# An encoder layer on eight cores: the norm factor of each token is applied to the products instead of to their input

## The edit

- The root is no longer applied to x. `hT_hi` and `hT_lo` are made of x times the channel weights alone, tile by tile as x lands, in between the squares; the steps `h` are gone. `dn` 0 begins between them. The first weight unit and the parameters are loaded between the x tiles.
- For each `dn` product VectorE multiplies both banks by `x_rs` into `dn_raw` in SBUF and frees the banks; ScalarE's middle tap (one of 544 columns instead of two of 270) and VectorE's four other taps (four instead of eight) read that copy.
- `w_ba` is scaled by the channel weights on VectorE ahead of `bap`, and VectorE takes its result out with `x_rs` (before, ScalarE copied it).
- A small product `krs` brings `x_rs` to the tokens' partitions, and ScalarE takes the attention keys and values (`akv`) out with it as a scale.
- GpSimd builds `hown_tok` as (hi + lo) x `x_rs` instead of a copy of x.

```diff
 
-    order = [("xsq", k) for k in range(KT)] + [("ss",), ("rs",), ("h", 0)]
     first, second = pieces("dn", 0), pieces("dn", 1)
-    for k in range(KT):
-        order += ([("h", k + 1)] if k + 1 < KT else []) + [("split", k), first[k]] + (second[k - LAG:k - LAG + 1] if k >= LAG else [])
-    order += second[KT - LAG:] + [("hown",), ("hkey",)]
+    order = sum(([("xsq", k), ("split", k)] for k in range(4)), []) + first[0:2]
+    order += [("xsq", 4), ("split", 4), first[2], ("xsq", 5), ("split", 5), first[3], ("xsq", 6), ("split", 6), first[4], ("xsq", 7), ("split", 7)]
+    order += [("ss",), first[5], first[6], ("rs",), first[7]] + second + [("hown",), ("hkey",)]
     natural = [("nat", 0, t) for t in range(TILES)]
-    beside = {1: [("bias_a",), ("bap",)], 2: [("baT",)], 3: [("gates_s",)], 4: [("gates_a",)], 5: natural, 6: [("dnnorm", 0)]}
+    beside = {1: [("bias_a",), ("bap",)], 2: [("krs",), ("baT",)], 3: [("gates_s",)], 4: [("gates_a",)], 5: natural, 6: [("dnnorm", 0)]}
     for c in range(1, 8):
...
 
-FIRST_SPLITS = [ORDER.index(st) for st in (("h", 0), ("split", 1), ("split", 5))]
+FIRST_SPLITS = [ORDER.index(st) for st in (("split", 1), ("ss",), ("rs",))]
 for NUMBER, (_, BEFORE, _) in HI_PLACE.items():
...
             ident = CONST_COLS["sums"][0]
-            for k in range(KT):
-                sync.dma_start(xT[:, k, :], W["xs"][k]).then_inc(x_in[k], 16)
+            sync.dma_start(xT[:, 0, :], W["xs"][0]).then_inc(x_in[0], 16)
             sync.dma_start(par[:], W["params"]).then_inc(params_in, 16)
...
             done = min(RAW_N, n_units)
-            for u in range(3):
+            for k in range(1, KT):
+                if k == 2:
+                    load_unit(0)
+                sync.dma_start(xT[:, k, :], W["xs"][k]).then_inc(x_in[k], 16)
+            for u in range(1, 3):
                 load_unit(u)
...
                     for b in range(2):
-                        last = mm(db[(fs + b) % D_N][:, 0:BANK_W], ones[:], x_squares[:, k, b * BANK_W:(b + 1) * BANK_W], start=k == 0, stop=k == KT - 1)
+                        last = mm(db[(fs + b) % D_N][:, 0:BANK_W], ones[:], dns[:, k, b * BANK_W:(b + 1) * BANK_W], start=k == 0, stop=k == KT - 1)
                     if k == KT - 1:
...
                     banks = [d_claim(f + b) for b in range(2)]
-                    pe.wait_ge(ba_in, 16)
+                    pe.wait_ge(ba_scaled, 1)
                     for k in range(0, KT, 4):
...
                     last.then_inc(d_full, 2)
+                elif kind == "krs":
+                    bank = d_claim(f)
+                    pe.wait_ge(rs_made, 1)
+                    for n, j in enumerate((6, 1)):
+                        for side in range(2):
+                            c0 = piece_column(j + side) + HALO
+                            mm(bank[CHUNK * side:CHUNK * side + CHUNK, 2 * n:2 * n + 1], x_rs[:, c0:c0 + CHUNK], const("ident", cols=(0, 1)), start=True, stop=True)
+                    last = mm(bank[0:T, 1:2], x_rs[:, HALO:HALO + T], const("ident", cols=(0, 1)), start=True, stop=True)
+                    last.then_inc(d_full, 1)
                 elif kind == "baT":
...
 
-                fc = G_FIRST[("dn", c)]
-                for b in range(2):
-                    act.wait_ge(g_free[(fc + b) % G_N], (fc + b) // G_N + 1)
+                act.wait_ge(dn_conv, c + 1)
                 src = dnc[:, c % 3, :]
...
                     for b in range(2):
-                        bank = g_filled(fg + b)
-                        activation(dnc[:, c % 3, b * BANK_W:b * BANK_W + CONV_W], bank[:, HALO:HALO + CONV_W], ACT.Identity, scale=wcol).then_inc(tap_made, 1)
+                        act.wait_ge(g_free[(fg + b) % G_N], (fg + b) // G_N + 1)
+                    activation(dnc[:, c % 3, 0:XW - 2 * HALO], dn_raw[:, c % 2, HALO:XW - HALO], ACT.Identity, scale=wcol).then_inc(tap_made, 1)
                     if c:
...
                 elif kind == "akv":
+                    fk = D_FIRST[("krs",)]
+                    act.wait_ge(d_free[fk % D_N], fk // D_N + 1)
                     for b, (_, n) in enumerate(KEY_GROUPS):
-                        g_done(copy(akv_n[0:n, b, :], g_filled(fg + b)[0:n, 0:2 * ATTN_KV]), fg + b)
+                        g_done(activation(akv_n[0:n, b, :], g_filled(fg + b)[0:n, 0:2 * ATTN_KV], ACT.Identity, scale=st_x[0:n, b:b + 1]), fg + b)
                 elif kind == "dq":
...
                             act.wait_ge(x_squared, k)
-                        activation(x_squares[:, k, :], xT[:, k, :], ACT.Square).then_inc(x_squared, 1)
+                        activation(dns[:, k, 0:XW], xT[:, k, :], ACT.Square).then_inc(x_squared, 1)
                 elif kind == "rs":
...
                 elif kind == "split":
-                    act.wait_ge(h_scaled, a[0] + 1)
-                    copy(hT_hi[:, a[0], :], xT[:, a[0], :]).then_inc(h_high, 1)
+                    if a[0] == 0:
+                        act.wait_ge(params_in, 16)
+                    act.wait_ge(x_in[a[0]], 16)
+                    activation(hT_hi[:, a[0], :], xT[:, a[0], :], ACT.Identity, scale=param("mix", a[0])).then_inc(h_high, 1)
+                elif kind == "krs":
+                    free(copy(st_x[:, 0:3], filled(f)[:, 0:3]), f)
                 elif kind == "mxn":
...
                     free(copy(bT[0:AH, :], filled(f)[0:AH, 0:BIAS_N]), f)
-                elif kind == "bap":
-                    banks = [filled(f + b) for b in range(2)]
-                    copy(baT[:, 0:P].rearrange("p (h n) -> p h n", h=2), runs_of(banks[0], HALO, HALF, 2))
-                    free(copy(compact(baT, 1, 3), runs_of(banks[0], piece_column(1) + HALO, PIECE, 3)), f)
-                    free(copy(compact(baT, 4, 4), runs_of(banks[1], piece_column(4) + HALO - BANK_W, PIECE, 4)), f + 1)
                 elif kind == "qcT":
...
                     c = key[1]
-                    runs = [(b, dnc[:, c % 3, b * BANK_W:b * BANK_W + CONV_W], CONV_W) for b in range(2)]
-                    dve.wait_ge(tap_made, 2 * c + 2)
+                    for b in range(2):
+                        cols = slice(b * BANK_W, (b + 1) * BANK_W)
+                        ins = v.tensor_tensor(dn_raw[:, c % 2, cols], g_filled(fg + b)[:, 0:BANK_W], x_rs[:, cols], ALU.mult)
+                        ins.then_inc(g_free[(fg + b) % G_N], 1)
+                    n = XW - 2 * HALO
+                    y = dnc[:, c % 3, 0:n]
+                    dve.wait_ge(tap_made, c + 1)
                     for j in (0, 1, 3, 4):
-                        for b, y, n in runs:
-                            ins = v.scalar_tensor_tensor(y, g_filled(fg + b)[:, j:j + n], param("conv", j * 12 + (c + 4) % 12), y, ALU.mult, ALU.add)
-                            if j == 4:
-                                ins.then_inc(g_free[(fg + b) % G_N], 1)
+                        ins = v.scalar_tensor_tensor(y, dn_raw[:, c % 2, j:j + n], param("conv", j * 12 + (c + 4) % 12), y, ALU.mult, ALU.add)
                         if j < 4:
                             link(ins)
+                    ins.then_inc(dn_conv, 1)
                 elif kind == "by":
...
                         dve.wait_ge(x_squared, k)
-                        v.tensor_tensor(x_squares[:, k, :], xT[:, k, :], xT[:, k, :], ALU.mult).then_inc(x_squared, 1)
+                        v.tensor_tensor(dns[:, k, 0:XW], xT[:, k, :], xT[:, k, :], ALU.mult).then_inc(x_squared, 1)
                 elif kind == "ss":
...
                         ins = v.reciprocal(half, half)
-                    link(ins)
-                    dve.wait_ge(params_in, 16)
-                elif kind == "h":
-                    k = a[0]
-                    v.scalar_tensor_tensor(xT[:, k, :], xT[:, k, :], param("mix", k), x_rs[:], ALU.mult, ALU.mult).then_inc(h_scaled, 1)
+                    ins.then_inc(rs_made, 1)
+                    dve.wait_ge(rs_made, 1)
+                elif kind == "bap":
+                    dve.wait_ge(ba_in, 16)
+                    v.tensor_tensor(w_ba[:], w_ba[:], wide(param("mix", 0, KT), 4 * DH), ALU.mult).then_inc(ba_scaled, 1)
+                    banks = [filled(f + b) for b in range(2)]
+                    v.tensor_tensor(baT[:, 0:P].rearrange("p (h n) -> p h n", h=2), runs_of(banks[0], HALO, HALF, 2), runs_of(x_rs, HALO, HALF, 2), ALU.mult)
+                    c1, c4 = piece_column(1) + HALO, piece_column(4) + HALO
+                    free(v.tensor_tensor(compact(baT, 1, 3), runs_of(banks[0], c1, PIECE, 3), runs_of(x_rs, c1, PIECE, 3), ALU.mult), f)
+                    free(v.tensor_tensor(compact(baT, 4, 4), runs_of(banks[1], c4 - BANK_W, PIECE, 4), runs_of(x_rs, c4, PIECE, 4), ALU.mult), f + 1)
                 elif kind == "split":
...
                     dve.wait_ge(h_high, k + 1)
-                    v.tensor_tensor(hT_lo[:, k, :], xT[:, k, :], hT_hi[:, k, :].bitcast(F), ALU.subtract).then_inc(h_split, 1)
```

(25 more changed lines are left out.)

## What the kernel has to compute

```python
def rmsnorm(x, g):
    y = x32 * lax.rsqrt(jnp.mean(x32 * x32, axis=-1, keepdims=True) + EPS)
    return (y * g.astype(jnp.float32)).astype(x.dtype)
...
h = rmsnorm(x, norm_mix_g[l])
aq, ak, av, dq, dk, dv, dz, db, da, mq, gates = _split(h @ w_in[l], IN_SPLITS)
...
qkv = jax.nn.silu(dwconv_centred(jnp.concatenate([dq, dk, dv], axis=-1), conv_w))   # 5 taps over positions
```

## The kernel as it stood

| what | value |
|---|---|
| time, median of 3 runs (lowest to highest) | 533.61 us (532.37 to 534.32) |
| profiled execution, its own time / span of the slowest core | 528.58 us / 526.8 us |
| TensorE matmul busy | 454.6 us (86%) |
| VectorE (DVE) / ScalarE (ACT) / GpSimd (POOL) busy | 236.4 / 161.3 / 130.7 us |
| share of the chain that ended last: PE, DVE, DMA | 76%, 9%, 2% |
| last squares of x begin (timeline) | 12.33 us |
| TensorE's sum of squares done, first `dn` matmul begins (timeline) | 14.4 us, 22.41 us |
| DMA rate from 10 to 20 us | 321 GB/s |

### Its profile

The page is one execution under the profiler, slowest core; times in us unless marked ns, Lnnn a source line. Parts: engine busy times, 40 slices in busy tenths (PEclk is TensorE's granted clock), DMA queues, the critical chain, the costliest instruction groups (busy, mean ns, idle before and its releaser), DMA issues.

```text
span 526.8 us, 19601 instructions; the slowest of 8 cores (517.7 to 526.8 us)
## 1 busy us (share of the span) xinstructions
PE 454.6 (86%) x8798; PEld 345.4 (66%) x8798; DVE 236.4 (45%) x553; ACT 161.3 (31%) x376; POOL 130.7 (25%) x202
## 2 busy tenths in 40 slices
PE   6399988678799799859889897998889899999996
PEld 5289987447687577647658575665657567767641
DVE  2877489336437557512394841322235212332330
ACT  3345564563244142322332320000101124333220
POOL 1041031424832922474470550002001000000000
PEclk9799989899989999979899997978977999999999
DMA  7943212705103322230400449446683999999840
GB/s 221 332 136 96 81 40 81 233 8 164 41 18 117 115 82 81 82 93 4 130 35 2 163 142 302 163 119 244 208 314 111 368 315 328 327 327 347 273 177 21
DMA packets 24334, 84.85 MB, mean 161 GB/s; under 512 B 2723, under 2 KB 3899, under 8 KB 24123
## 3 DMA queue, kind: packets, MB, share of 16 engines
q1 hardware_dynamic: 24251, 83.59, 48.4%
HBM read 83.05 MB, written 0.27 MB: 158 GB/s over the span
## 4 chain that ended last, share of the span: by engine, by line
PE 76%; DVE 9%; issue 8%; ACT 4%; DMA 2%; POOL 1%; DVEq 0%; POOLq 0%; ACTq 0%
PE g_bank L860 19%; PE g_bank L856 9%; PE g_bank L910 6%; PE g_bank L867 4%; PE d_bank L1010 3%; PE g_bank L921 3%; PE d_bank L980 3%; PE d_bank L827 2%; PE d_bank L841 2%; PE d_bank L1023 2%; PE d_bank L1028 2%; PE d_bank L1162 2%; PE g_bank L916 2%; PE d_bank L1048 2%; PE d_bank L1094 1%
## 5 line engine op out<-in xcount | busy, mean ns | idle before, releaser
L2168 POOL TENSOR_TENSOR nm<-nn,cst 128x256 f32<-128x256 f32 x72 | 48.7, 677 | 64.6 <-PE d_bank L982 44.1
L1942 DVE TENSOR_TENSOR yx<-yx,d_bank 128x512 f32<-128x512 f32 x48 | 31.1, 684 | 45.7 <-PE d_bank L1023 44.5
L1588 ACT COPY wx<-d_bank 128x256 f32<-128x256 f32 x48 | 15.5, 375 | 75.4 <-PE d_bank L982 75.3
L910 PE MATMUL g_bank<-hT_hi,w_hi 128*128 128x274 f32 x128 | 28.0, 301 | 11.5 <-DVE hT_lo L1766 10.0
L1701 DVE SCALAR_TENSOR_TENSOR dnc<-g_bank,par,dnc 128x270 f32<-128x270 f32 x64 | 28.8, 493 | 15.4 <-ACT dnc L1407 14.6
L860 PE MATMUL g_bank<-raw,hown_tok 128*32 128x256 f32 x464 | 33.8, 399 | 2.2 <-issue 2.2
L980 PE MATMUL d_bank<-yx,nm 64*64 64x64 f32 x480 | 22.6, 237 | 14.7 <-issue 12.9
L980 PEld LDWEIGHTS d_bank<-yx,nm 64*64 64x64 f32 x480 | 18.4, 146 | 24.3 <-issue 22.5
L1638 DVE TENSOR_TENSOR w_lo<-raw,w_hi 128x1024 fp32r<-128x1024 f32 x18 | 22.4, 1250 | 22.3 <-ACT w_hi L1361 22.3
L2041 DVE SCALAR_TENSOR_TENSOR u_c<-d_bank,par,u_c 128x64 f32<-128x64 f32 x44 | 9.5, 277 | 48.5 <-ACT u_c L1612 48.5
L910 PEld LDWEIGHTS g_bank<-hT_hi,w_hi 128*128 128x128 f32 x128 | 20.6, 194 | 13.4 <-issue 11.7
(11 more groups left out here) (410 smaller groups left out, 1103.4 us busy)
## 6 DMA issues: line engine op xcount, KB each, us to landing
raw<-in_stream SPq DMA_DIRECT2D x76, 512.0 KB, 5.4
raw_more<-in_stream SPq DMA_DIRECT2D x35, 512.0 KB, 7.6
raw_late<-in_stream SPq DMA_DIRECT2D x21, 512.0 KB, 8.0
raw_chain<-in_stream SPq DMA_DIRECT2D x12, 512.0 KB, 8.3
xT<-in_xs SPq DMA_DIRECT2D x8, 274.0 KB, 6.6
cst<-in_consts SPq DMA_DIRECT2D x1, 1777.0 KB, 17.4
mx<-in_mem SPq DMA_DIRECT2D x1, 1024.0 KB, 9.9
bias<-bias_rows SPq DMA_DIRECT2D x1, 664.1 KB
```

The lines of the kernel that those rows point to most:

```text
L910: last = mm(banks[b][:, 0:BANK_W], w[:, k, :], x_[:, kt, b * BANK_W:(b + 1) * BANK_W], start=start, stop=stop)
L1942: free(v.tensor_tensor(y, y, filled(f)[:, :], ALU.subtract), f)
L2168: say(g_.tensor_tensor(nm[:, b, l % 2], nn[:, b], four(pair_mask(l)), ALU.mult), nm_made)
```

## Expected

VectorE was taken to bound the start and TensorE the rest: `dn` 2 at 38 to 38.5 instead of 41.82 us, 1.5 to 2 us lost to half clock, 1.6 us of waits removed, leaving about 3 us: 530.6 us, range 527 to 534.

## On the chip

Change in run time: +2.0%.

The changed kernel takes 542.92 us (median of 4 runs, 541.12 to 544.14) against 532.99 us before (median of 4, 530.29 to 534.32): the ratio is 1.0201, with a 95% interval of 1.0147 to 1.0255. It is slower by about 10 us. Some executions, here and in the experiments, run in a slower state with a lower granted clock on some cores: medians are over all runs of a kernel, ratios and intervals over the runs outside that state.

What follows compares the result with a forecast made beforehand.

Steps and rivals of the forecast that it cites:

- From there to the end TensorE is the chain, so what remains, about 3 us, should arrive.: After the early products TensorE sets the pace to the end, so the remaining gain of about 3 us reaches the total.
- The way to a slower kernel (537 us): Each of eight products adds about 1.2 us of VectorE time, VectorE 97% busy from 70 to 80 us; slower: chance 0.14.
- The sum of squares is read at about 17 us.: At the head, x 7 lands about 2 us later, so VectorE reads the sum of squares at about 17 us.
- 6.3 us for each of the first two products: VectorE's way out of `dn` 0 and 1: multiplications, a wait for ScalarE's tap, four taps and a split, 6.3 us each.
- `dn` 2 at 38 to 38.5 us: After VectorE's queue to 36 us and 2 us of `bap`, `dn` 2 begins at about 38 to 38.5 instead of 41.82.
- should restart at half clock, which gives 1.5 to 2 us of the gain back: TensorE, idle for most of 24 to 36 us, restarts at half clock, costing 1.5 to 2 us of the gain.
- The banks come free earlier, 1.6 us.: Later, banks come free after the multiplication instead of after the taps, removing 1.6 us of TensorE's waits.

## Review

### Why the prediction was wrong

The kernel was to take 530.6 us, 3 us less than before, and took 542.9, some 10 us more. The main cause is the new order of engines on the way out of each DeltaNet product. Before, ScalarE's middle tap read TensorE's bank as soon as it was full. Now VectorE multiplies first, ScalarE taps, VectorE goes on; each engine walks its steps in order, so each waits for whatever the other has in front. With that part alone put into the kernel before, whose x is still scaled at the head, it was 1.59% slower (1.08% to 2.11%): 8 of the 10 us by the slowest cores, some of which ran at a lower clock in those runs, and 5.9 us by the cores that did not. With the middle tap moved to VectorE in the changed kernel, the excess fell from 2.01% to 0.80%, although VectorE then had 4 us more to do (and ScalarE 6 us less, at a busy share of 30%).

- **"From there to the end TensorE is the chain, so what remains, about 3 us, should arrive."** This is the step that failed: what the start gained was to come through the rest of the kernel unchanged. The chain of waits of the kernel before was read as if every engine would keep its place in it. In the changed kernel, from the gates' first activation to the first copy of the transposed keys, 14.7 us pass instead of 10.6 us (means of eight cores): ScalarE stands 4.2 us at a tap, because the multiplication it needs is in VectorE's queue behind another product's taps, a weight split and the gates' arithmetic, and the copies that free TensorE's banks are behind that tap in ScalarE's queue. TensorE was busy for 4.79 of the 10 us from 70 to 80 us, before for 9.95.
- **The way to a slower kernel (537 us): 1.2 us more of VectorE's time for each of eight products, VectorE being 97% busy from 70 to 80 us.** The place was right, the series VectorE, ScalarE, VectorE was named, and the 1.2 us came out where ScalarE was free (0.79 for the multiplications, 0.90 of waiting and 3.25 for the taps, against 3.72 for the taps before). But a full VectorE was not the reason, and the way was held for unlikely. VectorE's busy time didn't grow (236.4 to 235.1 us) and from 70 to 80 us it was down to 6.88 us of 10. Part of its 97% before was not work either: the gates' small instructions took 5.0 us there beside GpSimd's squares and 1.7 us in the changed kernel, where GpSimd stood idle. What cost the time is the wait that the series put on ScalarE, 4.21 us ahead of the copies that TensorE needs; it was in no sum.
- **"The sum of squares is read at about 17 us."** It was read at 22.9 us (before at 14.4). Two things were left out: the splits stand between the squares on VectorE and ScalarE (the last squares begin at 17.49 us instead of 12.33, with no load to wait for), and TensorE has five pieces of the first product in front of the last part of the sum. With those pieces moved behind the sum the root's reciprocals started 3.2 us earlier and `bap` 2.0 us earlier, yet the kernel was still 1.70% slower than the one before. The share of the splits was not tested by itself.
- **6.3 us for each of the first two products, and `dn` 2 at 38 to 38.5 us.** From the first to the second product's multiplication it took 6.05 us (29.61 to 35.66), so the term was right; `dn` 2 began at 45.98 us, since the whole row started 6 us late and `bap` was slow.
- **TensorE "should restart at half clock, which gives 1.5 to 2 us of the gain back".** Right. TensorE had been idle for 10.06 us ahead of `bap`, which took 3.88 us instead of 2.06; the granted clock was 0.50 from 42.10 to 45.98 us, where that product ran, and 1.00 under it in the kernel before. The Trainium skill ("TensorE: Matmul & The Clock Gate", Part 1: The HAM clock gate) says that the array falls to 1.2 GHz when it has stood idle and gets 2.4 GHz back under work; the trace agrees, with a mean of 663 ns for these matmuls against 397 ns before. In the kernel with the new head alone (taps out of PSUM as before, the root left out of the key and value products) `bap` started 0.2 us earlier than before and the gates 2.5 us later; of these 2.7 us, 1.7 are the slow `bap` (3.75 instead of 2.06 us) and 0.5 the added product `krs`, and that kernel lost 3.6 us in all.
- **The banks come free earlier, 1.6 us.** Right by itself: TensorE's wait for banks in front of the product groups is gone. But at the transposes TensorE now waits 5.26 us for a copy of ScalarE, where it had no such wait before.
- A smaller loss lies from the key copies to `kT` (ScalarE's copies of the normed keys, transposed once more): 31.0 us instead of 29.8 (30.1 with the head alone). With the way out alone it was 31.2 us, but 30.2 to 30.3 on the two cores with the higher clock, so how much of it comes with the way out is open. Part of it may be the stretched taps told below; the split of this 1.2 us was not tested.

The change does what it was written for: `dn` 0 starts 8.3 us earlier (14.16 instead of 22.41 us). But the first thing its results need is the root, which is 9.3 us later, and VectorE's queue between the root and `bap` decides when `dn` 2 may begin.

### What to carry to other kernels

Before an operand's scaling is moved behind a product, write down for each result which engines it passes on the way out, and what stands in each of their queues ahead of it; a result that goes from engine A to B and back to A pays both queues, however short the instructions are. Look above all where the second engine has long work of its own, such as a row of table loads. And if a factor is to be applied late, the path that makes the factor must come no later for it: squares and sums go ahead of the work that no longer needs the factor. (Here that order alone brought the factor 3.2 us forward, but no gain in time that is clear of noise.)

### What the runs showed of the hardware

The taps that read SBUF were stretched while GpSimd worked; the taps out of PSUM were not. The two lines are single taps of VectorE in the changed kernel, from its timeline:

```profile
82.55 1.44 DVE L1714 SCALAR_TENSOR_TENSOR dnc<-dn_raw,par,dnc 128x544 f32<-128x544 f32 x1
...
107.95 1.01 DVE L1714 SCALAR_TENSOR_TENSOR dnc<-dn_raw,par,dnc 128x544 f32<-128x544 f32 x1
```

Their median is 0.785 us; at 82.24 us GpSimd had begun to square the keys, and from 105.31 us it worked on the decays. Before, no tap out of PSUM took over 0.501 us, though the last ones (91.76 to 95.48 us) ran beside GpSimd's work too. Two rows of taps thus took 4.57 and 4.16 us instead of 3.25. The Trainium skill ("GPSIMD Engine Reference", 1. Specifications) says that GpSimd shares its SBUF interfaces with VectorE, and that VectorE's instructions with two SBUF inputs contend with it; this trace agrees: the tap has become such an instruction, and both sides pay (GpSimd's decay products took 0.97 us each here, in the kernel before about 0.62). Short instructions were stretched by the largest factor: before, some products of the gates of 16 or 32 columns took 0.90 to 1.06 us beside GpSimd's squares, and in the changed kernel, with GpSimd idle, 0.17 to 0.19 us.

Reading the copy made the taps cheaper by the column, but less than the instruction count says: 544 columns out of SBUF took 0.785 us, 270 out of PSUM 0.491 us, so four taps instead of eight save 3.93 - 3.14 = 0.79 us a product, and the two multiplications cost 0.87 us. The middle tap on VectorE (a multiplication by one number for each partition) took 0.504 us for the same 544 columns.
